# Gated group norm of an SSD layer: channel sums by TensorE with tokens on partitions, roots spread back into PSUM

## The edit

The squares of a gated tile are kept in the tile of `zT` that held its gate, so no square waits for an addition. TensorE sums them with the squares as the stationary operand and one column of ones as the moving one: tokens come to stand on partitions, in 5 blocks of tokens (four of 128, one of 8), 4 tiles each, accumulated in PSUM; a group's sums are 128 x 5. Root and reciprocal are taken on that. TensorE spreads the result back: the column of a block, broadcast to 128 columns, is the stationary operand and the identity the moving one, which gives 128 x 520 in PSUM, and VectorE scales the tiles from there. The even rests move to VectorE, the odd ones stay on GpSimd. TensorE's order is sums 0, sums 1, spread 0, sums 2, spread 1, sums 3, spread 2, spread 3. The semaphore `own_read` of the attention is dropped, and `hw_copied` counts in its place.

```diff
+    GTOK = [(c, META + c * P, P) for c in range(4)] + [(4, T, S)]
+    GFIRST = BASE["ssd_out"] % 2 * 4
+    gsquare = zT
+    groot = rstd[:, 0:SG * 5].rearrange("p (g c) -> p g c", c=5)
+    def gspread(g):
+        return acc[:, 4 - GFIRST + g % 2 * 2:6 - GFIRST + g % 2 * 2, :].rearrange("p b n -> p (b n)")
...
 # TensorE
-        for g in range(SG):
-            pe.wait_ge(gsum_ready, g + 1)
-            if g >= 2:
-                pe.wait_ge(gstd, g - 1)
-            for h in range(2):
-                mm = nc.tensor.matmul(acc[:, (g % 2) * 2 + h, 0:(N - META) // 2], ones[:], ssum[:, half_of(META, h)],
-                                      start=True, stop=True)
-            mm.then_inc(gsum_done, 1)
-        pe.wait_ge(gstd, SG)
-        pe_singles(pe, "ssd_out", XT, lambda kt: yh[:, kt], lambda kt: yl[:, kt], lambda kt: pe.wait_ge(yl_ready, kt + 1))
+        def group_sums(g):
+            pe.wait_ge(gsq, GAIN * (g + 1))
+            if g >= 2:
+                pe.wait_ge(gstd, g - 1)
+            for c, first, m in GTOK:
+                for t in range(GAIN):
+                    mm = nc.tensor.matmul(acc[0:m, GFIRST + 2 + g % 2, c:c + 1], gsquare[:, g * GAIN + t, first:first + m], ones[:, 0:1],
+                                          start=(t == 0), stop=(t == GAIN - 1))
+            mm.then_inc(gsum_done, 1)
+        def group_spread(g):
+            pe.wait_ge(ginv_ready, g + 1)
+            if g >= 2:
+                pe.wait_ge(yn_ready, GAIN * (g - 1))
+            for c, first, m in GTOK:
+                mm = nc.tensor.matmul(gspread(g)[:, c * P:c * P + m], groot[0:m, g, c:c + 1].broadcast_to([m, P]), ident[0:m, 0:m],
+                                      start=True, stop=True)
+            mm.then_inc(gspread_done, 1)
+        group_sums(0)
+        for g in range(SG):
+            if g + 1 < SG:
+                group_sums(g + 1)
+            group_spread(g)
+        def low_ready(kt):
+            pe.wait_ge(yl_ready if kt % 2 else yl_even, kt // 2 + 1)
+        pe_singles(pe, "ssd_out", XT, lambda kt: yh[:, kt], lambda kt: yl[:, kt], low_ready)
...
 # ScalarE
-        for g in range(SG):
-            for t in range(GAIN):
-                n = g * GAIN + t
+        def squares(g):
+            for n in range(g * GAIN, (g + 1) * GAIN):
                 act.wait_ge(gated, n + 1)
-                if n >= 1:
-                    act.wait_ge(gsum_step, n)
-                nc.scalar.activation(sq[:, META:N], xbc[:, n, META:N], ACT.Square).then_inc(gsq, 1)
+                nc.scalar.activation(gsquare[:, n, META:N], xbc[:, n, META:N], ACT.Square).then_inc(gsq, 1)
+        def roots(g):
             act.wait_ge(gsum_done, g + 1)
-            if g:
-                act.wait_ge(yn_ready, GAIN * g)
-            nc.scalar.activation(halves(rstd[:, META:N]), acc[:, (g % 2) * 2:(g % 2) * 2 + 2, 0:(N - META) // 2], ACT.Sqrt, bias=epsc[:, 0:1],
-                                 scale=SG / DI).then_inc(gstd, 1)
+            sums = acc[:, GFIRST + 2 + g % 2, 0:5]
+            nc.scalar.activation(groot[:, g, 0:4], sums[:, 0:4], ACT.Sqrt, bias=epsc[:, 0:1], scale=SG / DI).then_inc(act_chain, 1)
+            nc.scalar.activation(groot[0:S, g, 4:5], sums[0:S, 4:5], ACT.Sqrt, bias=epsc[0:S, 0:1], scale=SG / DI).then_inc(gstd, 1)
...
+        squares(0)
+        squares(1)
+        for g in range(SG):
+            roots(g)
+            if g + 2 < SG:
+                squares(g + 2)
+            highs(g)          # the copies to yh, as before
         act_rounds(act, "ssd_out")
...
 # VectorE
         gate(0)
+        gate(1)
         for g in range(SG):
-            if g + 1 < SG:
-                gate(g + 1)
             dve.wait_ge(gstd, g + 1)
-            chain.link(nc.vector.reciprocal(rstd[:, META:N], rstd[:, META:N]))
-            for t in range(g * GAIN, (g + 1) * GAIN):
-                y = xbc[:, t, META:N]
-                nc.vector.scalar_tensor_tensor(y, y, featp[:, 1, t:t + 1], rstd[:, META:N], ALU.mult, ALU.mult
+            nc.vector.reciprocal(groot[:, g, 0:4], groot[:, g, 0:4]).then_inc(dve_side, 1)
+            nc.vector.reciprocal(groot[0:S, g, 4:5], groot[0:S, g, 4:5]).then_inc(ginv_ready, 1)
+            if g + 2 < SG:
+                gate(g + 2)
+            dve.wait_ge(gspread_done, g + 1)
+            for n in range(g * GAIN, (g + 1) * GAIN):
+                y = xbc[:, n, META:N]
+                nc.vector.scalar_tensor_tensor(y, y, featp[:, 1, n:n + 1], gspread(g)[:, 0:N - META], ALU.mult, ALU.mult
                                                ).then_inc(yn_ready, 1)
+            for n in range(g * GAIN, (g + 1) * GAIN, 2):
+                dve.wait_ge(yh_ready, n + 1)
+                nc.vector.tensor_tensor(yl[:, n, META:N], xbc[:, n, META:N], yh[:, n, META:N].bitcast(F32), ALU.subtract
+                                        ).then_inc(yl_even, 1)
...
 # GpSimd
-        for g in range(SG):
-            for t in range(GAIN):
-                n = g * GAIN + t
-                pool.wait_ge(gsq, n + 1)
...
-                    ins = nc.gpsimd.tensor_copy(ssum[:, META:N], sq[:, META:N])
-                    ins.then_inc(gsum_step, 1)
-                else:
-                    pool.wait_ge(gsum_step, n)
-                    nc.gpsimd.tensor_tensor(ssum[:, META:N], ssum[:, META:N], sq[:, META:N], ALU.add).then_inc(gsum_step, 1)
...
-            for t in range(GAIN):
-                n = g * GAIN + t
-                pool.wait_ge(yh_ready, n + 1)
-                nc.gpsimd.tensor_tensor(yl[:, n, META:N], xbc[:, n, META:N], yh[:, n, META:N].bitcast(F32), ALU.subtract
-                                        ).then_inc(yl_ready, 1)
+        for n in range(1, XT, 2):
+            pool.wait_ge(yh_ready, n + 1)
+            nc.gpsimd.tensor_tensor(yl[:, n, META:N], xbc[:, n, META:N], yh[:, n, META:N].bitcast(F32), ALU.subtract
+                                    ).then_inc(yl_ready, 1)
```

More of the change, by code:

```diff
@@ L652, in build @@
     ki_sq, ki_sum, ki_ready = sem("ki_sq"), sem("ki_sum"), sem("ki_ready")
-    tile_done, tile_read, own_read = sem("tile_done"), sem("tile_read"), sem("own_read")
+    tile_done, tile_read = sem("tile_done"), sem("tile_read")
     hw_turned, hw_copied = sem("hw_turned"), sem("hw_copied")
@@ L817, in dots @@
             if v == 16:
-                pe.wait_ge(own_read, 2)
+                pe.wait_ge(hw_copied, 5)
             parts = 2 if w > 512 else 1
@@ L1424, in own_product @@
                     wib[0:1].rearrange("p (s e) h -> p s e h", e=2)[:, :, e], ALU.max, ALU.mult)
-                ins.then_inc(own_read if e else dve_side, 1)
+                ins.then_inc(hw_copied if e else dve_side, 1)
         def cached_scores():
             dve.wait_ge(sdots_done, SBANKS)
-            nc.vector.tensor_copy(scs[:, :, 0:NPG], acc[:, 1, 0:P].rearrange("p (g s) -> p s g", s=S)).then_inc(own_read, 1)
+            nc.vector.tensor_copy(scs[:, :, 0:NPG], acc[:, 1, 0:P].rearrange("p (g s) -> p s g", s=S)).then_inc(hw_copied, 1)
         def sample_keys():
-            dve.wait_ge(own_read, 2)
+            dve.wait_ge(hw_copied, 5)
             chain.link(nc.vector.tensor_reduce(scs[0:1, :, NPG], own.rearrange("p (s h) -> p s h", s=S), AX.X, ALU.add))
@@ L1810, in build @@
     hs_stored = [sem("hs_stored0"), sem("hs_stored1")]
-    gated, gsq, gsum_ready, gsum_done, gstd = sem("gated"), sem("gsq"), sem("gsum_ready"), sem("gsum_done"), sem("gstd")
+    gated, gsq, ginv_ready, gsum_done, gstd = sem("gated"), sem("gsq"), sem("ginv_ready"), sem("gsum_done"), sem("gstd")
+    GTOK = [(c, META + c * P, P) for c in range(4)] + [(4, T, S)]
[4 more added lines that the diff above has]
+        return acc[:, 4 - GFIRST + g % 2 * 2:6 - GFIRST + g % 2 * 2, :].rearrange("p b n -> p (b n)")
     yn_ready, yh_ready, yl_ready = sem("yn_ready"), sem("yh_ready"), sem("yl_ready")
@@ L2048, in pe_ssd @@
         pe.wait_ge(h_ready, SG * 5)
-        for g in range(SG):
-            pe.wait_ge(gsum_ready, g + 1)
+        pe.wait_ge(e_ready, 2 * len(UNITS))
+        pe.wait_ge(bt_ready, len(UNITS))
+        pe.wait_ge(cb_ready, len(UNITS))
+        pe.wait_ge(yo_ready, len(UNITS) - SG)
+        pe.wait_ge(xr_ready, len(UNITS))
+        def group_sums(g):
+            pe.wait_ge(gsq, GAIN * (g + 1))
             if g >= 2:
                 pe.wait_ge(gstd, g - 1)
-            for h in range(2):
-                mm = nc.tensor.matmul(acc[:, (g % 2) * 2 + h, 0:(N - META) // 2], ones[:], ssum[:, half_of(META, h)],
-                                      start=True, stop=True)
-            mm.then_inc(gsum_done, 1)
-        pe.wait_ge(gstd, SG)
-        pe_singles(pe, "ssd_out", XT, lambda kt: yh[:, kt], lambda kt: yl[:, kt], lambda kt: pe.wait_ge(yl_ready, kt + 1))
+            for c, first, m in GTOK:
[9 more added lines that the diff above has]
+                mm = nc.tensor.matmul(gspread(g)[:, c * P:c * P + m], groot[0:m, g, c:c + 1].broadcast_to([m, P]), ident[0:m, 0:m],
```

(47 more changed lines are left out.)

## The computation

```python
y = y + d_skip.astype(jnp.float32)[:, None] * xh.astype(jnp.float32)
y = y.reshape(B, L, D_INNER) * jax.nn.silu(z.astype(jnp.float32))
y = rms_norm(y.reshape(B, L, SSD_GROUPS, D_INNER // SSD_GROUPS),
             gate_norm.reshape(SSD_GROUPS, D_INNER // SSD_GROUPS)).reshape(B, L, D_INNER)
return y.astype(x.dtype) @ w_out, state, new_conv

def rms_norm(x, g):
    xf = x.astype(jnp.float32)
    y = xf * lax.rsqrt(jnp.mean(xf * xf, axis=-1, keepdims=True) + EPS)
    return (y * g.astype(jnp.float32)).astype(x.dtype)
```

## Where the time went without the edit

| | before |
|---|---|
| time, median of 3 (lowest to highest) | 2644.01 us (2641.77 to 2645.05) |
| profiled execution, its own time | 2641.9 us |
| span of the profile | 2640.2 us |
| TensorE matmul busy, whole span | 2482.1 us (94%) |
| VectorE / ScalarE / GpSimd busy, whole span | 1301.8 / 746.6 / 783.7 us |
| matmul busy in 2100 to 2120 us, inside the gating | 2.10 us of 20, granted clock 0.50 |
| VectorE / ScalarE / GpSimd busy in 2100 to 2120 us | 11.19 / 3.88 / 10.63 us |
| granted clock in 2160 to 2180 / 2180 to 2200 us (ssd_out) | 0.87 / 1.00 |

### One profiled run, no edit

The page is one execution under the profiler, slowest core; times in us unless marked ns, Lnnn a source line. Parts: engine busy times, 40 slices in busy tenths (PEclk is TensorE's granted clock), DMA queues, the critical chain, the costliest instruction groups (busy, mean ns, idle before and its releaser), DMA issues.

```text
span 2640.2 us, 48017 instructions
## 1 busy us (share of the span) xinstructions
PE 2482.1 (94%) x19652; PEld 2332.2 (88%) x19652; DVE 1301.8 (49%) x1776; ACT 746.6 (28%) x1100; POOL 783.7 (30%) x467
## 2 busy tenths in 40 slices
PE   8999999996799999999999999999979539999999
PEld 8999999753567999999999999999968339999999
DVE  5333355767653533334533335777578652533333
ACT  3221232221243212122322213324565221222122
POOL 3311341242002432034432034202643443331130
PEclk9999999996689999999999999999989659999999
DMA  4223223344032222322222222323440002222322
GB/s 155 97 90 120 79 100 110 98 144 162 1 135 90 80 95 72 104 80 79 98 93 74 102 89 70 137 95 119 190 162 2 33 16 96 81 90 84 112 69 92
DMA packets 61002, 250.55 MB, mean 95 GB/s; under 512 B 9376, under 2 KB 25888, under 8 KB 41056
## 3 DMA queue, kind: packets, MB, share of 16 engines
q1 hardware_dynamic: 56672, 223.94, 24.6%
q0 software_dynamic: 4224, 25.17, 2.8%
HBM read 233.58 MB, written 15.49 MB: 94 GB/s over the span
## 4 chain that ended last, share of the span: by engine, by line
PE 87%; POOL 4%; DVE 4%; issue 3%; ACT 2%; DMA 0%; DVEq 0%; POOLq 0%; ACTq 0%
PE acc L598 47%; PE acc L628 22%; PE acc L753 4%; PE acc L1054 1%; PE acc L1992 1%; POOL xT L2412 1%; PE acc L1075 1%; PE acc L911 1%; PE acc L821 1%; PE acc L2039 1%; PE acc L1063 1%; PE acc L2032 1%; POOL wl L2403 1%; PE acc L1043 1%; POOL yl L2487 1%
## 5 line engine op out<-in xcount | busy, mean ns | idle before, releaser
L598 PE MATMUL acc<-xh,wh 128*128 128x268 f32 (+1 forms) x3344 | 686.3, 287 | 19.9 <-DVE xl L410 16.1
L598 PE MATMUL acc<-xl,wh 128*128 128x268 f32 (+1 forms) x3344 | 686.2, 287 | 0.0
L598 PE MATMUL acc<-xh,wl 128*128 128x268 f32 (+1 forms) x3344 | 683.7, 286 | 0.0
L598 PEld LDWEIGHTS acc<-xh,wh 128*128 128x128 f32 x3344 | 521.7, 189 | 21.0 <-issue 16.0
L401 DVE TENSOR_TENSOR wl<-raw,wh 128x2048 fp32r<-128x2048 f32 x185 | 430.5, 2327 | 205.9 <-ACT wh L342 205.9
L598 PEld LDWEIGHTS acc<-xh,wl 128*128 128x128 f32 x3344 | 522.6, 189 | 0.0
L598 PEld LDWEIGHTS acc<-xl,wh 128*128 128x128 f32 x3344 | 522.0, 189 | 0.0
L342 ACT ACTIVATE wh<-raw 128x2048 fp32r<-128x2048 f32 x194 | 370.3, 1909 | 507.6 <-PE acc L628 410.5
L553 POOL TENSOR_TENSOR gh<-scr,ones 128x536 f32 (+1 forms) x88 | 94.5, 1074 | 950.7 <-DVE scr L430 950.7
L423 DVE TENSOR_TENSOR scr<-acc,rstd 128x536 f32<-128x536 f32 (+1 forms) x88 | 62.7, 713 | 514.6 <-PE acc L598 514.5
L628 PE MATMUL acc<-gh,wh 128*128 128x268 f32 (+1 forms) x1408 | 287.9, 286 | 0.9 <-POOL gl L554 0.9
(11 more groups left out here) (423 smaller groups left out, 2987.6 us busy)
## 6 DMA issues: line engine op xcount, KB each, us to landing
raw<-in_w_ffn_in SPq DMA_DIRECT2D x88, 1024.0 KB, 4.8
raw<-in_w_ffn_out SPq DMA_DIRECT2D x32, 768.0 KB, 4.2
raw<-in_w_ssd_in SPq DMA_DIRECT2D x21, 1024.0 KB, 4.8
raw<-in_w_ffn_out SPq DMA_DIRECT2D x32, 640.0 KB, 4.0
raw<-in_w_attn_in SPq DMA_DIRECT2D x9, 1024.0 KB, 4.8
kic<-in_kpages SPq DMA_DIRECT2D x64, 128.0 KB, 2.8
xT<-in_state_ssm SPq DMA_DIRECT2D x8, 1024.0 KB, 6.9
out_hs<-xT SPq DMA_DIRECT2D x8, 1024.0 KB, 5.0
```

The costliest lines, as they stand in the source:

```text
L598: mm = nc.tensor.matmul(acc[:, slot * 4 + 2 * t + h, 0:(N - lo) // 2], w[:, slot, c:c + P], x[:, kt, half_of(lo, h)], start=(kt == 0 and w ...
```

## Expected

The gating, 78.2 us with TensorE nearly idle, was taken as the bound. A front of 21.5 us, further groups of 30 and 0.7 ahead make 52 us, so 26 gained: 2618 us, range 2608 to 2628.

## Timing with the edit

Faster: a run takes 1.2% less time than it did.

The changed kernel takes 2610.37 us (median of 4, 2609.01 to 2612.66) against 2643.59 us for the kernel before on the same chip: ratio 0.988, interval 0.9868 to 0.9892, 33 us faster. The profiled executions span 2608.5 and 2640.2 us, 31.7 us apart; they are single executions and not the medians.

The account below looks back on a forecast made before the run.

Parts of the forecast that it names:

- the further groups: Gating, three groups after the first: scaling 3.8, last copy 0.7, two VectorE rests 2.6, root and reciprocals 0.7, spread 2.2; about 10 us each.
- the four large reciprocals: Gating, one per group on VectorE at 3.4 us each: claimed as work the change removes.
- The two groups of sums ahead of the first spread: Gating on TensorE: sums of groups 0 and 1 stand before the first spread, 7.4 us a group, 14.8 us together.
- 2.2 us for a spread: Gating on TensorE: spreading one group's result was put at 2.2 us at the low clock of this stretch.
- A gate product of 0.94 us: Start of the gating: the first four gate products were put at 3.8 us, half of 7.55 in the kernel before.
- a scaling of 0.95: Gating, each further group: scaling was put at 3.8 us a group, read from the kernel before.
- The front: Start of the gating: gate products 3.8, a square 0.7, two groups' sums 14.8, spread 2.2; together 21.5 us.
- The clock: TensorE's clock might rise because TensorE is busier, giving up to 8 us more gain; no separate chance given.
- GpSimd and VectorE slowing one another: Mutual slowdown of the two engines could take 5 us from the gain; no separate chance given.
- The strongest way to a slower kernel: One-column products cannot hide weight loads: 0.6 us a pass, 160 passes, some 96 us on TensorE, about 2665 us; slower 0.02.
- The sharing of the rests: Gating: GpSimd's rests, 1.66 us each, are halved; VectorE gets eight at about 1.3 us.

## Afterwards

### Why the prediction was right

The forecast was 26 us less, 2618 us, by shortening a stretch in which TensorE stood idle; the measurement is 33 us less, 2610.37 us. Direction and mechanism held; several terms were mis-sized, most of them to the same side, and the path through the further groups was another than the one that was summed.

**The main cause.** Before, the squares of a group went one by one through a single buffer to GpSimd's additions, and the next group's additions waited for GpSimd's rests, so the whole relay of square, addition, sum, root, reciprocal, scaling, copy and rest ran once per group, 22.1 us each. The chain of waits of the kernel before shows one turn of it, from sum to sum (start us, us, what):

```profile
2091.07 2.08 PE acc L2055 x4
...
2098.85 3.02 POOL yl L2487 x2
...
2102.25 3.43 POOL yl L2487 x2
2105.68 1.04 POOL ssum L2477
...
2113.17 2.11 PE acc L2055 x4
```

In the changed kernel the groups follow one another after 9.72 us, and the stretch from the scan's end to ssd_out is 48.9 us instead of 78.2. Two things broke the relay. The first is that the squares are kept and TensorE adds them in PSUM. With that alone put into the kernel before, it took 2624.59 us, 18.9 us less, and a group took 17.1 us. The second is what the kept squares make possible: two groups are gated and squared ahead, so sums, roots and rests of different groups overlap. With both of these, the rests shared, the sums made by a stationary matrix of ones, and the large roots and reciprocals left as they were, the kernel took 2601.91 us, 40.8 us less. Its groups followed each other after 9.9 us instead of 17.1: the next group's squares, 2.2 us, and sums, 6.3 us, had left the chain, and its gate products, 2.5 us, had entered it. The overlap was not tried apart from the shared rests in that form. In the changed kernel moving all rests back to GpSimd changed nothing that could be measured (2609.42 against 2610.37 us), but there TensorE set the pace. So that the overlap has most of the second step is read from the chain, and not shown by a run of its own.

**The small roots and the spread together gave nothing.** The change sums with the squares stationary and a single column of ones moving, to get 128 x 5 sums whose root and reciprocal are cheap. That removes four reciprocals of 3.4 us from VectorE, but it puts 40 sum instructions and 10 of spread per group on TensorE. The form with the ones stationary, with large roots and reciprocals and without any spread, was 2601.91 us, some 8 us faster than the changed kernel. The prediction counted the four large reciprocals as removed cost. In the form that kept them they stayed on the path, 3.4 us in each group, and yet its groups followed each other after 9.9 us with gate products and 7.5 without, against 9.72 and 8.52 in the changed kernel. It saved at the start, with 13.0 us ahead of the first scaling instead of 17.0, and at the end, with an ssd_out that began 8.1 us ahead of the last group's scaling, as it had no spread to wait for. TensorE's clock has a small part in this: the granted clock rose within the first wide sums, and 16 instructions took 6.35 us, where four at the low clock had taken 2.10; from these rows it is an estimated 2 us of the start.

**The two groups of sums ahead of the first spread, 14.8 us, and 2.2 us for a spread.** They took 14.43 and 2.53 us. An instruction was priced by products of eight columns in the attention, 0.15 to 0.22 us; it came out at 14.43 / 80 = 0.18 us. The term of the sums held, and that of a spread was 0.3 us short.

**A gate product of 0.94 us, a scaling of 0.95.** They took 0.62 and 0.69 us. The prediction read them from the kernel before, where GpSimd's additions and rests ran at the same time. These terms were read under the wrong conditions: the change takes GpSimd's work away, and with it the slowdown it caused. With only GpSimd's copies and additions taken out of the kernel before, its first eight gate products took 4.97 us, as in the changed kernel, instead of 7.55. When all rests were put back on GpSimd, four gate products beside them took 4.71 instead of 2.50 us. The Trainium skill, "SBUF — State Buffer", section "Who interferes with whom", says that a VectorE instruction with two SBUF inputs contends with a GpSimd instruction that reads SBUF. These numbers agree. The scaling is faster because GpSimd, with the odd rests alone, starts later beside it: in the kernel before with nothing but the rests shared, four scalings that still read the reciprocals from SBUF took 2.77 us too. Its operand in PSUM helps where GpSimd starts early. With all rests on GpSimd, the first of them began 1.5 us into the four scalings, and these took 2.75 us with that operand in PSUM and 3.80 with it in SBUF, in the kernel before without GpSimd's copies and additions.

**The front (first gate products, a square, two groups' sums, a spread), 21.5 us, and the further groups, 10 us each.** From the first gate product to the end of the first spread it was 20.2 us, as the gate products and the first square were 1.3 us shorter. The further groups took 9.72, 9.73 and 8.52 us, 28.0 instead of 30. The total was near, but by another path than the one summed: the prediction chained scaling, copy, rests, root and spread, and for the first two of the three it was TensorE that paced, 7.19 us of sums and 2.53 of spread. The prediction's own terms for those made 9.6 us, just below its chain of 10.0, and it did not set the two against each other. Only the last group went by its chain: scaling 2.75 us for 3.8, no copy for 0.7, two rests 2.95 for 2.6, small reciprocals 0.14 for 0.7 with the root, spread 2.60 for 2.2. With only a quarter of the column sums made, the pace fell to 8.53 us and the kernel took 2599.59 us. Both limits lay within 1.2 us of each other, so the wrong one cost little in the sum; that was luck.

**The clock.** A gain of up to 8 us was left open for a clock that would rise because TensorE is busier. Within the gating it did not rise: with TensorE busy for all of a 20 us stretch the granted clock was 0.50. It rose sooner once ssd_out had begun, and ssd_out took 92.19 us instead of 94.40. Together with 29.3 us in the gating this makes 31.5 of the profiles' difference of 31.7.

**GpSimd and VectorE slowing one another**, for which up to 5 us were left, shows in the rests: 1.5 us each on VectorE where 1.3 were reckoned, against 0.65 us where VectorE was not held up. It reached the end in one group only, the last before ssd_out.

**The strongest way to a slower kernel**, one-column products at 0.6 us a pass, did not come: 0.18 us was measured. A weight load's record is 332 ns long, but 80 loads, a fifth of them with 8 columns, followed one another within 14.4 us, beside the products. The 2665 us named for that case also left the spreads out: 96 us of sums, 5.2 us ahead of them and four spreads of 2.2 are 110 us instead of 78.2, which gives 2676.

**The sharing of the rests** was reckoned as a relief for GpSimd. Alone in the kernel before it gave 2.3 us of 33: a group still took 22.1 us, since the two rests of GpSimd ended 6.6 us after they began, where four had taken 6.8. The first of the two lasted 5.39 us while VectorE's rests and gate products ran beside it.

### What to carry to other kernels

When several engines hand small tiles to one another, keep the intermediate result of every tile instead of passing it through one buffer, and add in PSUM what TensorE sums anyway: this made the larger step possible, running two groups ahead. Before an idle TensorE is given many small products to make another engine's tile small, price both on the path: here 40 sum instructions and 10 of spread, at 0.18 and 0.25 us each, took 9.7 us a group and kept the next product waiting for the last spread, and the form that kept a large reciprocal of 3.4 us a group was some 8 us faster. Durations of VectorE that were read beside a working GpSimd don't hold for a version that leaves GpSimd idle. Moving half of GpSimd's work to VectorE need not relieve GpSimd, if both then read SBUF at the same time.

### What the runs showed of the hardware

- In this kernel products with one moving column did not bring the clock up. In 2084 to 2130 us of the changed kernel TensorE was busy 39.27 of 46 us and the granted clock 0.50 throughout. In the same place, with the ones stationary and 260 columns moving, it was 0.92 in the window 2093 to 2096 us and 0.50 again in 2102 to 2105, after a pause of 3.94 us; TensorE was busy only 32.35 of the 47 us from 2084 to 2131, with a granted clock of 0.75 on average. Which property of the two streams makes the difference was not tried.
- A weight load (PEld, LDWEIGHTS: `128x8` is 128 rows by 8 columns) went by its columns, not its rows. At the low clock, in the changed kernel:

```profile
L2072 PEld LDWEIGHTS acc<-ones,zT 128*128 128x128 f32 x128 | 27.6, 332 | 5.6 <-issue 5.5
...
L2082 PEld LDWEIGHTS acc<-ident,rstd 8*128 8x128 f32 x8 | 2.0, 308 | 0.9 <-issue 0.9
L2072 PEld LDWEIGHTS acc<-ones,zT 128*8 128x8 f32 x32 | 1.0, 89 | 0.1
```

  Loading 8 rows by 128 columns took 308 ns, 128 by 128 took 332 and 128 by 8 took 89. The Trainium skill, "TensorE: Matmul & The Clock Gate", section "LDWEIGHTS (loading the stationary operand)", says that the time goes by columns and not by the contraction size; the rows agree. So the load for the last block of 8 tokens is about a quarter of a full one in a sum (128 x 8) and nearly a full one in a spread (8 x 128).
- When VectorE and GpSimd made rests at the same time, each reading two tiles in SBUF, it was not always the same engine that was slowed, though GpSimd's first rest began 0.5 us ahead of VectorE's each time. In the changed kernel two took 3.04 us on VectorE and 2.98 on GpSimd. With the sums made by stationary ones and the large reciprocals kept, they took 1.30 us on VectorE and 4.20 on GpSimd. In the kernel before with only the rests shared, VectorE's two took 1.31 us and its four gate products 2.52, and GpSimd's first rest alone 5.39. What decides between them, these runs leave open.
